# Gated chunk MLP of a two-layer trunk: the bias of the token mix on ScalarE, the gate as one operation of 512 columns

**Profiler page.** How to read it: one execution, slowest core, us unless ns; L and a number is a source line. 1 busy time by engine, 2 the same in 40 slices (tenths; PEclk the granted TensorE clock), 3 DMA queues, 4 the chain that set the end, 5 groups by cost and what they waited for, 6 DMA issues and landing times.

```text
span 1809.0 us, 31155 instructions; the slowest of 8 cores (1779.0 to 1809.0 us)
## 1 busy us (share of the span) xinstructions
PE 1439.3 (80%) x11348; PEld 969.5 (54%) x11348; DVE 857.9 (47%) x1615; ACT 704.3 (39%) x1314; POOL 447.4 (25%) x504
## 2 busy tenths in 40 slices
PE   0776578996799998677876767799959999968987
PEld 0543234664788887233343433346549988853433
DVE  0366121336566777223452651215556667742445
ACT  3467585442233333211133777735323332322210
POOL 0133000333535443000001330004343535420000
PEclk9998799998899999788998989999969999979999
DMA  9802643610000010654107031053000000052233
GB/s 212 114 20 33 80 55 44 83 25 13 1 3 23 25 24 6 100 70 69 25 1 125 19 65 24 3 81 40 13 12 1 25 1 24 25 87 46 48 65 116
DMA packets 92420, 83.61 MB, mean 46 GB/s; under 512 B 8048, under 2 KB 85872, under 8 KB 92272
## 3 DMA queue, kind: packets, MB, share of 16 engines
q0 software_dynamic: 65728, 58.04, 23.0%
q1 hardware_dynamic: 26544, 23.59, 4.4%
HBM read 128.90 MB, written 10.75 MB: 77 GB/s over the span
## 4 chain that ended last, share of the span: by engine, by line
PE 59%; DVE 12%; DMA 11%; issue 8%; ACT 8%; POOL 2%; DVEq 0%; ACTq 0%; POOLq 0%
PE pp L674 8%; PE pp L679 8%; PE pp L760 7%; DMA wr<-w_in 5%; ACT arena L927 4%; DVE arena L1068 4%; PE pp L418 4%; PE pp L755 3%; DMA wr<-w_mod 3%; PE pp L555 3%; PE pp L770 2%; DVE arena L1076 2%; PE pp L500 2%; PE ps L522 2%; PE ps L760 2%
## 5 line engine op out<-in xcount | busy, mean ns | idle before, releaser
L760 PE MATMUL pp<-hT,wr 128*128 128x512 bf16 x616 | 153.9, 395 | 32.5 <-DMA wr<-w_in 32.5
L927 ACT ACTIVATE arena<-pp 128x1024 bf16<-128x1024 f32 x160 | 156.7, 1022 | 51.0 <-PE pp L500 50.4
L1068 DVE TENSOR_TENSOR arena<-pp,arena 128x512 f32<-128x512 f32 (+2 forms) x141 | 87.1, 627 | 165.5 <-ACT arena L1048 145.3
L1068 DVE TENSOR_TENSOR arena<-twoI,pp 128x512 f32<-128x512 f32 x112 | 76.8, 685 | 144.1 <-PE pp L674 123.2
L1006 ACT COPY arena<-pp 128x512 f32<-128x512 f32 x80 | 46.9, 586 | 223.0 <-PE pp L679 223.0
L760 PEld LDWEIGHTS pp<-hT,wr 128*128 128x128 bf16 x616 | 61.5, 100 | 112.3 <-issue 44.7
L1550 POOL DMA_DIRECT2D wr<-w_in x32 | 28.5, 895 | 374.2 <-PE pp L755 185.0
L679 PE MATMUL pp<-arena 128*128 128x128 f32 x768 | 108.1, 284 | 12.0 <-DVE arena L1068 8.9
L1048 ACT ACTIVATE arena<-pp 128x512 f32<-128x512 f32 x77 | 46.0, 597 | 180.2 <-PE pp L760 176.5
L1068 DVE TENSOR_TENSOR arena<-arena 128x512 bf16<-128x512 f32 (+3 forms) x196 | 104.7, 552 | 18.5 <-POOL arena L1628 8.5
L522 PEld LDWEIGHTS ps<-arena 128*128 128x128 bf16 x1280 | 53.2, 100 | 106.8 <-issue 103.5
(11 more groups left out here) (306 smaller groups left out, 2837.3 us busy)
## 6 DMA issues: line engine op xcount, KB each, us to landing
wr<-w_in POOLq DMA_DIRECT2D x28, 1024.0 KB, 13.5
wm<-w_mod POOLq DMA_DIRECT2D x16, 512.0 KB, 6.1
wr<-w_br POOLq DMA_DIRECT2D x6, 1024.0 KB, 12.2
wr<-w_mod POOLq DMA_DIRECT2D x4, 1024.0 KB, 39.7
x<-xin SPq DMA_DIRECT2D x8, 512.0 KB, 17.2
wr<-w_o POOLq DMA_DIRECT2D x4, 1024.0 KB, 13.2
y<-x SPq DMA_DIRECT2D x8, 512.0 KB, 2.6
nckv<-arena SPq DMA_DIRECT2D x16, 128.0 KB, 1.7
```

The lines of the kernel that those rows point to most:

```text
L760: x = pe.matmul(out=gl[:], lhsT=wgp[:, kc, (oc_ % 4) * 128:(oc_ % 4 + 1) * 128], rhs=hT[:, kc, hf * 512:(hf + 1) * 512], start=(kc == 0), ...
L927: act.activation(out=PT[idx % 2], in_=SP2.tile("S", l, idx)[:], func=AF.Exp, scale=SC).then_inc(*act_attn.up(("PT", l, idx)))
L1068: return dve.tensor_tensor(out=out, in0=in0, in1=in1, op=op)
```

**Timings so far.**

- time, median of 3 runs: 1809.43 us (1809.1 to 1850.35)
- profiled execution: time, span: 1810.69 us, 1809.0 us (core 5; cores 1779.0 to 1809.0)
- busy: PE 1439.3 us (80%), DVE 857.9 (47%), ACT 704.3 (39%), POOL 447.4 (25%)
- granted clock of the cores: 0.922 to 0.939 of full speed
- branch C of layer 0: cu/cv matmuls from 395.8 us, last of them end near 427.7, next stage's matmuls start at 437.26
- branch C of layer 1: next stage's matmuls start at 1324.56
- 407 to 428 us: PE busy 19.64 of 21 us, granted clock 1.00
- 235 to 242 us (attention): PE busy 4.60 of 7 us, granted clock 1.00

**Computes.**

```python
def _chunk_mlp(u, v, p):
    u = jax.nn.gelu(u)
    vf = jax.nn.gelu(v).astype(jnp.float32)
    mu = jnp.mean(vf, axis=-1, keepdims=True)
    var = jnp.mean(jnp.square(vf - mu), axis=-1, keepdims=True)
    vn = ((vf - mu) * lax.rsqrt(var + EPS) * p['cm_ln_g'] + p['cm_ln_b']).astype(u.dtype)
    vr = vn.reshape(B, T // CM_CHUNK, CM_CHUNK, CM_GROUPS, CM_GW)
    sv = jnp.einsum('gpq,bnqgc->bnpgc', p['w_s'], vr) + jnp.swapaxes(p['b_s'], 0, 1)[:, :, None]
    return u * sv.reshape(B, T, CM_WIDTH)
...
    # in the layer: proj = h @ w_in gives cu, cv, z_c and the inputs of branches A and B
    o_c = _chunk_mlp(cu, cv, p)
    br = jnp.stack([o_a * jax.nn.silu(z_a), o_b * jax.nn.silu(z_b), o_c * jax.nn.silu(z_c)], axis=2)
    yb = jnp.einsum('btnw,nwd->btnd', br, p['w_branch'])
    y = jnp.sum(gates * yb, axis=2) @ p['w_o']
```

**Change tried.** ScalarE now empties the bank of the token mix: four operations of 128 columns per block add the bias and write float32 to `qsq`, a buffer of the stage before. In ScalarE's order they stand after the gelus of block t, for block t-3, and after the loop for blocks 5 to 7. VectorE waits for them and multiplies all 512 columns with the gate in one operation; the bank counts as free when ScalarE is done.

```diff
@@ TensorE, c_mlp
                     tb = t - 2
                     if 0 <= tb < 8:
-                        ps = bank(MM, ("sv", l, tb), dve_c, ("oc", l, tb))
+                        ps = bank(MM, ("sv", l, tb), act_c, ("svb", l, tb))
@@ ScalarE, c_mlp
                     act.activation(out=gv[tb % 2], in_=MM.tile("cv", l, tb)[:], func=AF.Gelu_apprx_tanh).then_inc(*act_c.up(("cv", l, tb)))
+                    if tb >= 3:
+                        c_bias(l, tb - 3)
+                for tb in range(5, 8):
+                    c_bias(l, tb)
+
+            def c_bias(l, tb):
+                bs = colp[:, l * NCOL + C_BS:l * NCOL + C_BS + 4]
+                w.wait_ge(*pe_c.at("sv", l, tb))
+                if tb >= 2:
+                    w.wait_ge(*dve_c.at("oc", l, tb - 2))
+                for g in range(4):
+                    x = act.activation(out=qsq[tb % 2][:, g * 128:(g + 1) * 128], in_=MM.tile("sv", l, tb)[:, g * 128:(g + 1) * 128],
+                                       func=AF.Identity, bias=bs[:, g:g + 1], scale=1.0)
+                x.then_inc(*act_c.up(("svb", l, tb)))
@@ VectorE, c_mlp
-                cb0 = l * NCOL
-                bs = colp[:, cb0 + C_BS:cb0 + C_BS + 4]
                 for t in range(8 + 4):
                     tb = t - 3
                     if 0 <= tb < 8:
-                        w.wait_ge(*pe_c.at("sv", l, tb))
+                        w.wait_ge(*act_c.at("svb", l, tb))
                         if tb >= 2:
                             w.wait_ge(*pe_c.at("ocT", l, tb - 2))
-                        ps = MM.tile("sv", l, tb)
-                        for g in range(4):
-                            x = stt(oc[tb % 2][:, g * 128:(g + 1) * 128], ps[:, g * 128:(g + 1) * 128], bs[:, g:g + 1],
-                                    gu[tb % 4][:, g * 128:(g + 1) * 128], ALU.add, ALU.mult)
-                        x.then_inc(*dve_c.up(("oc", l, tb)))
+                        tt(oc[tb % 2], qsq[tb % 2], gu[tb % 4], ALU.mult).then_inc(*dve_c.up(("oc", l, tb)))
```

**Predicted.** The prediction took TensorE as nearly the limit where the change acts, with VectorE working behind it. Waits in the loop and a longer tail made 12.5 us a layer, 25 in two: 1834 us, range 1824 to 1848.

**Outcome.** New time over old: 1.0161, so slower.

The changed kernel takes 1837.83 us (median of 4 runs, 1835.78 to 1839.69). Against the kernel before the ratio is 1.0161, 95% interval 1.0144 to 1.0179: 1.6% slower, 28.4 us between the medians 1809.43 and 1837.83. (Some executions were disturbed, among them 1850.35 and 1885.35 us of the kernel before, and are not compared.) The profiled execution took 1839.21 us with a span of 1837.7 us on core 2, the eight cores took 1810.4 to 1837.7 us.

The account below looks back on a forecast made before the run.

Parts of the forecast that it names:

- What the change removes: VectorE's four bias-and-gate operations, 1.12 us a block, become one of 0.68: 0.44 us less, 7 us in all at most.
- the price of the bias in the chain: Between cv's matmuls and the transposes: four ScalarE operations of 0.457 us, overlapping to 1.5; whole wait 3.4 us instead of 0.4.
- The loop and the tail: Four blocks a layer start behind the wait, 10.8 us; after the last matmuls 9.5 becomes about 11.5 us, 2 more.
- The other side: If ScalarE's bias operations slip in ahead of need, only VectorE's saving is left: 1806 us, not slower.
- The clock: In longer TensorE gaps the clock may fall; half-clock blocks cost up to 3.5 us each, 1855 us; given little weight.

**Why the prediction was right in kind, and which terms of its sum were off.**

**The main cause.** The four bias operations were put into ScalarE's instruction stream behind the gelu of cv of the newest block. Each engine takes its instructions in order. So the gate of block t-3, whose token mix had long been in its bank, couldn't be multiplied until the matmuls of block t were over and their gelu done, and TensorE, whose next instructions were the transposes of a gated block, stood idle meanwhile: 2.83 us a block, 16.2 us instead of 4.6 in a layer. With only the place changed, the same operations ahead of the gelus, the kernel took 1812.4 us, ratio 0.9973, the loop of the stage (from the first to the last of its cu/cv matmuls) 30.5 us instead of 41.1, and the tail (from there to the next stage) 10.1 instead of 12.0; before the change they were 31.3 and 10.1. That is the whole loss of the stage, so it is neither ScalarE's added 17.5 us of work nor the extra hop between engines. The Trainium skill, PSUM — Partial Sum Buffer, section Engine vs sequencer instructions, says that the queues of ScalarE and VectorE are strict first-in-first-out and that matmuls start and complete in program order; by that rule moving one call should remove the wait, and the trace agrees (2.83 us to 0.22).

**What the change removes: right.** 0.44 us of VectorE a block was forecast (1.12 to 0.68), and 0.43 measured (0.69). The forecast said that TensorE wouldn't let all of it through. The gate as one operation without ScalarE's part and without the bias gained 1.5 us of a possible 3.5 a layer.

**The step that failed: the price of the bias in the chain.** The forecast put 3.4 us between the end of cv's matmuls and the transposes (its terms add up to 3.48). The term that was mis-sized is the bias, 1.5 us, scaled from ScalarE operations with two pointer operands (0.457 us each). These have one, and measured were 0.377 us for one and 1.14 us for the four. The whole chain took 3.06 us (415.24, the end of the matmuls, to 418.30). A block was forecast at 7.1 us and took 6.9. That all terms are in series was right: with the bias as one operation of 512 columns (0.68 us) TensorE's wait fell by 0.45 us, with the gate in four pieces (0.90 us) it rose by 0.21. The Trainium skill, ScalarE: Activation LUTs, section What ACT_TABLE_LOAD costs, gives 280 ns + 0.833 ns a column for an activation whose bias is a pointer, and 93 ns of overlap between neighbours. An estimate by that page is 0.387 us for one and 1.27 for four; the trace has 0.377 and 1.14, so one agrees and four overlap more than the page says, by about 122 ns a pair.

**The loop and the tail: right within 1 us.** The forecast was 10.8 us more in the loop and 2 in the tail of each layer. Measured on cores at full clock were 9.8 in the loop (31.35 to 41.10) and 2.0 in the tail (10.08 to 12.05) of layer 0, 10.0 and 2.0 in layer 1, together 23.7 us. The forecast's own 10.8 and 2 make 12.8 a layer and not the 12.5 it wrote, so its terms say 25.6 us for both layers, about 2 more than the stage lost.

**The total: 25 us forecast, 28.4 between the medians, inside the range of 1824 to 1848 us.** That the total came out above the forecast although the stage cost less than forecast rests on what the sum put at nothing, everything outside this stage. On the slowest core the time outside it was 1726.1 us before and 1731.1 with the change, 5.0 more. The change isn't shown to cause this. The kernels of the experiments have the same instructions outside the stage, and there the slowest core took 1730.0 us with the bias ahead of the gelus, 1727.5 with the bias in one operation, 1724.9 with only the gate changed and 1729.1 with the gate in four: the one that lost nothing in the stage has 3.8 us more outside it too. The kernel before also took 1814.4 us when it was run beside the experiments, against which 1837.8 is 23.4 us more, close to the stage's 23.7. Why the rest moves by some us between executions stays open. So the total came near by a piece of luck: a bias term that was too large and a rest that wasn't in the sum pull in opposite directions.

**The other side: right in direction.** The forecast said that with the bias ahead of need VectorE's saving would be left, 1806 us, 3.4 less than before. With the call moved the stage lost 1.6 us in both layers together (0.8 in each loop, nothing in the tails), and the ratio 0.9973 allows anything from 0.4 to 9 us less. What was called the other side of the forecast is what the same change gives in another line of the program.

**The clock: the weight was too small, though not for the slowest core.** The forecast argued that TensorE would hold full clock at some 60% busy since it had held it at 66%. In the trace of the change that was so in thirteen of sixteen loops, those of the slowest core among them; the other three took 42.6 to 45.6 us instead of 41.1 to 41.4. With nearly the same duty the clock fell in all sixteen loops of the kernel with one bias operation and in thirteen of sixteen with the gate in four. Where it fell, a block of the kernel with one bias operation took 7.9 us instead of 6.4. A busy share read from another stage doesn't settle it.

**What to carry to other kernels.**

When work moves to another engine, ask first where it stands in that engine's stream: it must come before the newest operation that has to wait, or every engine behind it inherits that wait. A saving on an engine that trails a nearly full TensorE is worth only what TensorE leaves idle (here 1.5 of 3.5 us a layer), while a term put in series between two blocks' matmuls costs its full length every block. Test such a change with one call moved before judging the idea. And before explaining the last few us of a difference, compare the stages in which no instruction was changed: here they took 1724.9 to 1731.1 us on the slowest core, in kernels that are equal there.

**What the runs showed of the hardware that was not expected.**

Making the chain shorter by 0.45 us a block didn't make the loop 1.8 us shorter but 0.3, because TensorE's granted clock fell for part of it: with a block of 6.9 us (4.1 busy) it stayed at full speed in thirteen of sixteen loops, with one of 6.4 us (4.0 busy) in none. A small loss was multiplied in the same way: with 0.21 us more a block a loop took anything from 41.9 to 49.6 us, and thirteen of sixteen lost clock. These are single traced executions, and the first may have run on another chip than the other two. What decides whether the clock holds wasn't tried.
